# A 32-expert MoE block on one core: order of the weight splits around the first two experts

**Profile.** How to read it: one execution, slowest core, us unless ns; L and a number is a source line. 1 busy time by engine, 2 the same in 40 slices (tenths; PEclk the granted TensorE clock), 3 DMA queues, 4 the chain that set the end, 5 groups by cost and what they waited for, 6 DMA issues and landing times.

```text
span 1643.3 us, 20668 instructions
## 1 busy us (share of the span) xinstructions
PE 1531.0 (93%) x6832; PEld 1247.3 (76%) x6832; DVE 1392.7 (85%) x1321; ACT 1053.6 (64%) x902; POOL 397.9 (24%) x322
## 2 busy tenths in 40 slices
PE   6796779978999999999999999999999999999786
PEld 5675566767888888888888888888888888888575
DVE  4499995767999999899999998999999989999565
ACT  4234553435777777777777777777777777777444
POOL 0034874011222222222222222222222222220000
PEclk8987556959999999999999999999999999999788
DMA  6111000237999999999999999999999999999551
GB/s 241 52 60 54 16 0 20 106 142 272 353 362 357 359 344 356 355 362 358 367 354 355 353 366 352 363 364 360 360 357 350 361 366 360 366 367 361 204 200 52
DMA packets 93284, 456.38 MB, mean 278 GB/s; under 512 B 13224, under 2 KB 13880, under 8 KB 60408
## 3 DMA queue, kind: packets, MB, share of 16 engines
q1 hardware_dynamic: 83664, 438.19, 71.1%
q0 software_dynamic: 9216, 16.80, 2.7%
q10 hardware_dynamic: 360, 0.86, 0.2%
HBM read 451.60 MB, written 20.97 MB: 288 GB/s over the span
## 4 chain that ended last, share of the span: by engine, by line
PE 80%; DVE 14%; issue 2%; ACT 2%; DMA 1%; SPq 0%; ACTq 0%; DVEq 0%
PE ps L1341 24%; PE ps L1343 24%; PE ps L1345 24%; DVE reg_a L1002 3%; PE ps L1636 2%; DVE work L972 2%; PE ps L1591 2%; PE ps L1598 2%; DVE m L971 1%; DVE w_lo L885 1%; DVE h L1285 1%; PE ps L1584 1%; DVE lg L1030 1%; DMA h<-in_x_dram 0%; ACT sq L810 0%
## 5 line engine op out<-in xcount | busy, mean ns | idle before, releaser
L885 DVE TENSOR_TENSOR w_lo<-raw_a,w_hi 128x2048 fp32r<-128x2048 f32 (+1 forms) x268 | 613.2, 2305 | 102.2 <-ACT w_hi L538 99.9
L538 ACT ACTIVATE w_hi<-raw_a 128x2048 fp32r<-128x2048 f32 (+1 forms) x272 | 519.9, 1918 | 169.8 <-PE ps L1345 167.2
L885 DVE TENSOR_TENSOR w_lo<-raw_b,w_hi 128x2048 fp32r<-128x2048 f32 x128 | 292.9, 2289 | 46.2 <-ACT w_hi L538 46.1
L1341 PE MATMUL ps<-w_hi,x_hi 128*128 128x512 f32 x1024 | 288.9, 404 | 2.5 <-DVE w_lo L885 2.5
L538 ACT ACTIVATE w_hi<-raw_b 128x2048 fp32r<-128x2048 f32 x128 | 245.3, 1917 | 65.2 <-PE ps L1345 65.2
L1343 PE MATMUL ps<-w_lo,x_hi 128*128 128x512 f32 x1024 | 280.0, 395 | 0.0
L1345 PE MATMUL ps<-w_hi,x_lo 128*128 128x512 f32 x1024 | 279.6, 395 | 0.0
L1343 PEld LDWEIGHTS ps<-w_lo,x_hi 128*128 128x128 f32 x1024 | 193.3, 189 | 45.7
L1345 PEld LDWEIGHTS ps<-w_hi,x_lo 128*128 128x128 f32 x1024 | 192.9, 188 | 45.1
L1341 PEld LDWEIGHTS ps<-w_hi,x_hi 128*128 128x128 f32 x1024 | 186.5, 190 | 39.9 <-DVE w_lo L885 2.9
L481 POOL DMA_INDIRECT xg<-xn_rows,gidx x32 | 73.5, 2296 | 423.2 <-issue 385.3
(11 more groups left out here) (227 smaller groups left out, 1867.7 us busy)
## 6 DMA issues: line engine op xcount, KB each, us to landing
raw_a<-in_w_up_dram SPq DMA_DIRECT2D x192, 1024.0 KB, 6.8
raw_b<-in_w_up_dram SPq DMA_DIRECT2D x64, 1024.0 KB, 6.9
raw_b<-in_w_down_dram SPq DMA_DIRECT2D x64, 1024.0 KB, 7.1
raw_a<-in_w_down_dram SPq DMA_DIRECT2D x64, 1024.0 KB, 8.8
raw_a<-in_w_in_dram SPq DMA_DIRECT2D x4, 1024.0 KB, 5.3
raw_a<-in_w_out_dram SPq DMA_DIRECT2D x4, 1024.0 KB, 4.9
y_in<-y_rows SPq DMA_DIRECT2D x4, 1024.0 KB, 4.9
raw_a<-y_rows SPq DMA_DIRECT2D x4, 1024.0 KB, 4.9
```

The lines of the kernel that those rows point to most:

```text
L538: nc.scalar.activation(dst[:, 0:width], raw[:, 0:width], ACT.Copy).then_inc(hi_done, 1)
L885: V.tensor_tensor(dst[:, 0:width], raw[:, 0:width], high[:, 0:width].bitcast(F32), ALU.subtract).then_inc(lo_done, 1)
L1341: mm(o, l_hi, r, start=start, stop=False)
```

**Timings so far.**

| | before |
|---|---|
| time, median of 3 runs | 1645.33 us (1639.91 to 1645.91) |
| the profiled execution: time, span | 1645.1 us, 1643.3 us |
| TensorE (PE) busy | 1531.0 us, 93% |
| VectorE (DVE) busy | 1392.7 us, 85% |
| ScalarE (ACT) busy | 1053.6 us, 64% |
| share of PE in the chain that ended last | 80% |
| up to the end of the gated bias sums | 0 to 358.87 us of the span |
| expert 0's turn on TensorE | 362.5 to 389.3 us |

**Task.**

```python
def moe(x, w_router, b_router, w_up, b_up, w_down, b_down):   # x: 512 x 1024
    logits = (x @ w_router).astype(jnp.float32) + b_router.astype(jnp.float32)
    top_v, top_e = lax.top_k(logits, TOP_K)                   # 4 of 32 experts
    gates = jax.nn.softmax(top_v, axis=-1)
...
    def expert_block(args):
        e, toks = args
        h = x[toks] @ w_up[e] + b_up[e]                       # w_up[e]: 1024 x 2048
        gt, lin = jnp.split(h, 2, axis=-1)
        gt = jnp.minimum(gt, SWIGLU_LIMIT)
        lin = jnp.clip(lin, -SWIGLU_LIMIT, SWIGLU_LIMIT)
        act = gt * jax.nn.sigmoid(SWIGLU_ALPHA * gt) * (lin + 1.0)
        return act @ w_down[e] + b_down[e]                    # w_down[e]: 1024 x 1024
...
    return jax.ops.segment_sum(y_rows, row_tok, num_segments=N).astype(x.dtype)
```

**Modification.** ScalarE's list: the copies to `w_hi` of expert 0's chunks 0 to 2 go ahead of the router's exponential, that of chunk 3 right behind it; before, all four came after the copy of the transposed gates. The copies of expert 1's first two chunks (numbers 8 and 9) go ahead of expert 0's sigmoid. VectorE's list: `w_lo` of chunk 0 is written before the four additions of the gated bias and no longer behind them; `w_lo` of chunk 8 is written before the gated linear unit (GLU) of expert 0, and that of chunk 9 between its two halves. No instruction is added or removed.

```diff
@@ -681,8 +681,15 @@
                                              ps[:, n, :].rearrange("p (k c) -> p k c", k=4), ACT.Copy).then_inc(thi_done, 1)
                 if t < NT:
                     squares(NT + t, h1_done, t + 1)
+            def split_first(m):
+
+                hi(m, split_hi(m), raw_slot(m), 16 * (raw_before(m) + 1), C0 + m - SPLIT1 + 1 if m < SPLIT1 else C0)
+
+            for m in range(3):
+                split_first(m)
             act.wait_ge(rex_in, 1)
             nc.scalar.activation(rt[:, 128:256], rt[:, 128:256], ACT.Exp).then_inc(rex_out, 1)
+            split_first(3)
             act.wait_ge(gtp_done, 1)
             nc.scalar.activation(gt_t[:, :], ps[0:64, 2, :], ACT.Copy).then_inc(gthi_done, 1)
 
@@ -696,8 +703,6 @@
 
                     s = ring % RAW
                     free = base + m - SPLIT + 1
-                    if isinstance(m, int) and m < SPLIT and isinstance(b, int):
-                        free = C0 + m - SPLIT1 + 1 if m < SPLIT1 else C0
                     hi(s, split_hi(ring), raw_slot(s), 16 * (raw_before(s) + 1 + blocks * b + turn), free)
 
                 def one(e, par, j=None):
@@ -711,16 +716,18 @@
 
                     first = isinstance(e, int) and e == 0
                     lastp = isinstance(e, int) and e == NE - 1
+                    second = isinstance(e, int) and e == 1
                     for u in range(UPC):
-                        if not (first and u < SPLIT):
+                        if not (first and u < SPLIT) and not (second and u < 2):
                             sp_chunk(u)
                         if u == 2 and not (isinstance(e, int) and e < 2):
                             y_copy(e - 2, par)
                         if u == 5 and not first:
                             a_hi_copy(e - 1)
                     if first:
-                        if not lastp:
-                            x_hi_copy(e + 1, 1 - par)
+                        x_hi_copy(e + 1, 1 - par)
+                        for m in (UPC, UPC + 1):
+                            split(m, m, m // RAW)
                         sig(e)
                         return
                     sp_chunk(UPC)
@@ -759,8 +766,9 @@
                     nc.scalar.activation(s_sb[:, :], ps[:, 0:2, :].rearrange("p a n -> p (a n)"), ACT.Sigmoid,
                                          scale=ALPHA).then_inc(sig_done, 1)
 
-                for u in range(SPLIT):
-                    split(u, u, 0)
+                if not isinstance(b, int):
+                    for u in range(SPLIT):
+                        split(u, u, 0)
                 x_hi_copy(0, 0)
                 one(0, 0)
                 one(1, 1)
@@ -1231,7 +1240,9 @@
                             a_lo_copy(e - 1)
                     if first:
                         x_lo_copy(e + 1, 1 - par)
+                        lo(base + UPC, split_lo(UPC), split_hi(UPC), raw_slot(UPC))
                         glu_in(e, par, True)
+                        lo(base + UPC + 1, split_lo(UPC + 1), split_hi(UPC + 1), raw_slot(UPC + 1))
                         glu_out(e, par)
                         return
                     split(UPC)
@@ -1244,10 +1255,10 @@
                     glu_out(e, par)
 
                 indices(0, 0)
+                lo(base, split_lo(0), split_hi(0), raw_slot(0))
                 if isinstance(b, int):
                     for t in range(NT):
                         gates_bias(t)
-                lo(base, split_lo(0), split_hi(0), raw_slot(0))
                 x_lo_copy(0, 0)
                 for u in range(1, SPLIT):
                     lo(base + u, split_lo(u), split_hi(u), raw_slot(u))
```

**Predicted.** The prediction had TensorE waiting for VectorE in two places, with a chain nearly all TensorE from expert 1's second chunk on. Gains of 1.0 + 2.0 + 1.4 = 4.4 us gave 1641 us, range 1636 to 1646.

**After the run.** About level: a run takes 0.44% less time than it did.

The changed kernel took 1637.09 us (median of 6 runs, 1636.25 to 1638.34) against 1645.62 us (6 runs, 1639.91 to 1646.64) on the same chip: ratio 0.9956, 95% interval 0.9941 to 0.9971. The ratio says 0.44% faster, some 7.2 us; the medians alone lie 8.5 us apart (0.9948). The time is inside the range forecast, and the gain is well above the 4.4 us of the sum. The profiled execution took 1638.34 us (before 1645.1), its span went from 1643.3 to 1636.5 us.

The account below looks back on a forecast made before the run.

Parts of the forecast that it names:

- the range forecast: Whole kernel: 1636 to 1646 us around a predicted 1641 us; 0.87 chance of ending within 0.5%.
- The first term: Start of expert 0: 1.4 us won on x_lo, 0.4 us allowed for a weight load, net 1.0 us.
- the other two: Between experts 0 and 1: net 2.0 us from the wait for w_lo, 1.4 us from the clock.
- The wait for `w_lo`: Between experts 0 and 1: TensorE's 2.5 us wait for w_lo of chunk 8 goes, net 2.0 us won.
- the mis-sized term: Between experts 0 and 1: sigmoid's table load behind two early copies delays sigmoid and following product by about 0.5 us.
- The clock: After the two waits: half a chance of keeping the 2.4 GHz level, so 1.4 of 2.8 us won.
- The start of expert 0: Before expert 0's turn: with w_lo done earlier, x_lo ends near 360.9, not 362.27; net 1.0 us won.
- the allowance of 0.4 us: Start of expert 0: cost of a weight load starting beside the token gather, 0.4 us.
- VectorE's part: Start of expert 0: x_lo's halves follow the x_hi copies sooner once w_lo is done earlier, 1.4 us won.
- The early `w_hi` copies: Start of expert 0: four early copies by themselves bring nothing, being done before they were needed already.
- Microseconds won early stay won: From expert 1's second chunk on, waits are nearly all TensorE, so microseconds won before should stay won.
- The noise: Whole kernel: the 4.4 us gain, 0.27%, is less than the spread of the runs before.

Follow-up runs that it names:

- one variant's trace: Changed kernel with the load of chunk 6 held until the gather of expert 0's tokens has landed: 1637.39 us, ratio 0.9954.
- four executions of one kernel: Kernel before with only the start of expert 0 changed: median 1643.15 us over 12 runs; three more took 1646.28, 1639.62 and 1646.49 us.

**Why the prediction's number held and three of its steps did not.**

**The outcome and its cause.** The kernel became 0.44% faster (1637.09 us against 1645.62). The main cause is the order of VectorE's work between the turns of experts 0 and 1. With the bias product of expert 1 done (it opens the expert's turn on TensorE), TensorE used to wait 2.48 us while VectorE finished the GLU and only then wrote `w_lo` of expert 1's first chunk, chunk 8; that idleness also dropped the granted clock to about 0.5, so that the chunk's twelve products took 5.5 us in place of 2.8. (`w_lo` is the remainder of the weights that VectorE writes, the GLU the gated unit that closes an expert's up-projection.) With `w_lo` written ahead of the GLU both are gone: from the end of expert 0's turn to expert 2's bias product the trace shows 39.35 us in place of 44.62, 5.27 less. That part of the change alone, with all before expert 0 left as it was, took 1637.14 us; the other part alone took 1643.15 us against 1644.91 (ratio 0.9989).

That the forecast came so near is luck in part. It added up 1.0 us at the start of expert 0, 2.0 for the wait and 1.4 for the clock, 4.4 in all; the traces show 0.4 us lost, 2.5 won and 2.8 won, 4.9 in all. The first term was 1.4 us too high, the other two 0.5 and 1.4 too low. What the medians show beyond that, up to 8.5 us, it did not have at all.

**The wait for `w_lo`: right, a little too small.** The forecast took 2.5 us for the wait and took off 0.5 us for a sigmoid delayed by its table load. The stretch from the end of expert 0 to the first product of expert 1 went from 6.21 us (389.31 to 395.52) to 3.75 us (390.44 to 394.19): 2.46 us. The sigmoid started 0.05 us after VectorE's first GLU step and delayed nothing, since ScalarE's two early copies ran from 385.46 on, while TensorE still had two chunks of expert 0 to do, and the table load (1.28 us) began at 389.20. The 0.5 us was the mis-sized term; it measured nothing.

**The clock: mechanism right, half the size.** The forecast gave half a chance to keeping the level, 1.4 of 2.8 us. In the changed kernel's trace the level was kept, at a granted clock of 1.00 where it had been 0.53, and 2.80 us came of it: 5.93 us from chunk 8's first product to chunk 9's before, 3.13 us after. That idleness is the cause was shown apart from the wait: with the wait left in place and both gaps, ahead of the bias product and ahead of chunk 8, filled by spare products, chunk 8's products ran at the full level and the kernel took 1640.90 us against 1644.91. With only the gap ahead of the bias product filled it took 1644.83 us against 1644.37: the 2.44 us gap that was left cost the level in its trace. The level after the gap that the change leaves is not certain either: in one variant's trace it fell there and cost 1.4 us.

**The start of expert 0: forecast as 1.0 us won, measured as 0.37 us lost.** The step that failed is the allowance of 0.4 us for a weight load that would start beside the gather of expert 0's tokens (the early `w_lo` frees the buffer for it). VectorE's part came out as forecast: with that load held back until the gather had landed, the stretch from the router's end to expert 0 took 12.55 us against 13.95 before, 1.40 us won as the forecast had it. But with the load let go, the gather landed 7.2 us after its issue in place of 4.4 (5.2 with the load held), TensorE waited 1.74 us for it, and the stretch took 14.32 us. The load cost 1.77 us, more than four times the allowance. A part of the delay that the forecast did not name is not the load's: with the load held the gather still landed 0.8 us later than before, and GpSimd's issue of it took 2.25 us, as in every trace in which VectorE was writing a `w_lo` beside it, against 1.24 us in every trace in which it was not. In the trace with the load held this held nobody up (the gather landed at about 356.8 us and TensorE came to it at 357.1), and it was not tried apart. The Trainium skill, DMA: Bandwidth & Descriptors, section "Queues, rings and completion order", says that each DMA engine takes turns between the queues that have work, packet by packet; by that rule a gather that moves 0.35 MB and a 1 MB load issued about a microsecond apart share the engines, and the landing times agree with it: 7.1 to 7.2 us in the six traces with such a load, 5.2 us with the load held, 4.3 to 4.6 us in the four traces without the early `w_lo`. The turns themselves show in no trace here.

**The early `w_hi` copies: nothing against it.** They were said to bring nothing by themselves, and the kernel with the whole start of expert 0 as before, copies and `w_lo`, lost nothing (1637.14 us). The copies alone were not tried.

**Microseconds won early stay won: right up to the last expert, and incomplete.** From expert 2's to the last expert's bias product the chain took 1058.84 us before and 1058.83 us after, and the same in every variant traced. What the forecast left out is the tail. It took 147.88 us in place of 150.53, another 2.65 us in the profiled pair: the same products of the chain run at half the speed for a shorter time there. How much of this belongs to the change is not settled. The four traces with the wait for `w_lo` removed all show 147.9 to 148.0 us; of seven with the wait in place, five show 150.5 to 150.7, one 149.65 (both gaps filled) and one 146.47. So the tail's clock differs between executions of one kernel, by up to 4 us of its length, and the change met the better half of it each time it was traced. That it does so because the tail begins earlier was not tried.

**The noise: right in kind.** The kernel before has times in two groups, around 1640 and around 1645 to 1646 us, and a median that sits in the slower one. In four executions of one kernel the gap between experts 0 and 1 was the same within 0.3 us; the faster execution had its 6 to 7 us from the stages before the router's end (1.8 to 2.2 us) and from the tail (4.0 to 4.2 us). So of the 8.5 us between the medians, 5.3 us are the change's own in the gap, 0.4 us are lost again at the start of expert 0, and the rest lies in stages that the change does not touch, where the clock differs between executions of one kernel. The ends of the two sets of times say the same: the fastest runs lie 3.7 us apart (1639.91 and 1636.25), the slowest 8.3 us (1646.64 and 1638.34), and the 4.9 us of the changed stages lie between.

**What to carry to other kernels.**

Where the matmul engine waits at a change of stage, look at the order of the vector engine's list: a result that the next stage needs first can be made ahead of the last step of the stage before, and the gain is the wait plus the slow products behind it, which a granted clock near half in the windows view gives away. Before freeing a buffer earlier, look at what its refill will run beside: a 1 MB load let go at the wrong microsecond turned a gain of 1.4 us into a loss of 0.4. Where a chunk of work for VectorE moves, look at the length of GpSimd's instructions beside it as well. And before believing a tail or a start that has changed in one pair of traces, trace the same kernel again.

**What the runs showed of the hardware that was not expected.**

- A gap of 2.44 to 2.49 us in TensorE's work, behind a bias product of 1.2 us, was followed by a chunk at the 1.2 GHz level in all six traces that had it. A gap of 2.58 us behind 27 us of dense work was followed at once by slow products (bias product 2.08 us) in one of the eight traces that had it; in the other seven the bias product took 1.19 to 1.21 us, and in the two of them with no second gap the level stayed. Filling that gap in the changed kernel changed no time (1636.94 us with, 1637.09 us without).
- One kernel, four executions: the mean granted clock was 0.928 in those of 1645.9 to 1646.5 us and 0.934 in that of 1639.6 us. The Trainium skill, TensorE: Matmul & The Clock Gate, section "What's actually happening", says that the gate's sampling is not tied to the start of a kernel, so that the number of slow products varies from run to run. By that rule the time for which the tail's products are slow may differ from one execution to the next, and the traces agree in part: the products of the chain in the tail lost 0.5 us to the low level in the fast execution and about 4.7 us in each of the three others, counted as the excess over 0.233 us for each product. What picks one or the other was not tried.
- An indirect gather of 128 rows landed 7.2 us after its issue beside a 1 MB load, 5.2 us with the load held until it had landed, and 4.4 us in the kernel before.
- GpSimd's issue of this gather took 2.25 us in the seven traces in which VectorE wrote a `w_lo` beside it (two inputs of 128x2048 fp32), and 1.24 us in the four in which it did not, at the same place in the program. No run changed this alone.
